# The opening of a diffusion step on one core: another order of its steps, an earlier third weight split, another share of the taps, another order of the buffers

**Trace summary.** The page is one execution under the profiler, slowest core; times in us unless marked ns, Lnnn a source line. Parts: engine busy times, 40 slices in busy tenths (PEclk is TensorE's granted clock), DMA queues, the critical chain, the costliest instruction groups (busy, mean ns, idle before and its releaser), DMA issues.

```text
span 1425.3 us, 18840 instructions
## 1 busy us (share of the span) xinstructions
PE 1356.0 (95%) x6715; PEld 1097.1 (77%) x6715; DVE 1064.8 (75%) x1350; ACT 756.0 (53%) x767; POOL 102.9 (7%) x129
## 2 busy tenths in 40 slices
PE   5999999999999989899999988999999999999997
PEld 3785457899999978678877766887888888888885
DVE  3579986433343456888888888988988888898986
ACT  3322345332222335656565545777777777777773
POOL 2001000401000000200000003600000000000003
PEclk9999999999999998999999998999999999999999
DMA  9698846999844223322212233999999999999994
GB/s 327 242 371 343 273 140 233 392 409 69 156 150 134 96 81 100 118 69 87 74 66 88 93 116 113 423 373 390 368 397 382 368 372 397 367 378 401 368 371 159
DMA packets 99210, 351.16 MB, mean 246 GB/s; under 512 B 7399, under 2 KB 51775, under 8 KB 70999
## 3 DMA queue, kind: packets, MB, share of 16 engines
q1 hardware_dynamic: 88416, 316.95, 62.6%
q0 software_dynamic: 8976, 28.65, 6.0%
q10 hardware_dynamic: 1767, 4.90, 0.9%
HBM read 326.12 MB, written 24.35 MB: 246 GB/s over the span
## 4 chain that ended last, share of the span: by engine, by line
PE 73%; DVE 11%; DMA 5%; ACT 4%; issue 4%; DVEq 0%; POOL 0%; ACTq 0%; SPq 0%; POOLq 0%
PE ps L287 20%; PE ps L289 19%; PE ps L288 19%; DMA raw<-in_ffn_w 3%; PE ps L1806 3%; DVE wl L271 3%; PE ps L1713 2%; DVE hm L1622 2%; PE ps L2052 2%; ACT wh L265 2%; PE ps L2083 2%; DVE v L1118 1%; PE ps L2056 1%; PE ps L2214 1%; PE ps L2173 1%
## 5 line engine op out<-in xcount | busy, mean ns | idle before, releaser
L271 DVE TENSOR_TENSOR wl<-raw,wh 128x2048 fp32r<-128x2048 f32 x253 | 575.7, 2290 | 130.1 <-ACT wh L265 129.2
L265 ACT ACTIVATE wh<-raw 128x2048 fp32r<-128x2048 f32 x253 | 483.8, 1916 | 294.6 <-PE ps L289 248.2
L287 PE MATMUL ps<-wh,xgh 128*128 128x512 f32 x432 | 172.1, 398 | 0.1
L289 PE MATMUL ps<-wh,xgl 128*128 128x512 f32 x432 | 169.3, 392 | 0.0
L288 PE MATMUL ps<-wl,xgh 128*128 128x512 f32 x432 | 169.1, 391 | 0.0
L287 PE MATMUL ps<-hTh,wh 128*128 128x384 f32 x480 | 164.6, 343 | 3.6 <-DVE hTl L428 2.5
L289 PE MATMUL ps<-hTh,wl 128*128 128x384 f32 x480 | 162.2, 338 | 0.0
L288 PE MATMUL ps<-hTl,wh 128*128 128x384 f32 x480 | 162.2, 338 | 0.0
L287 PE MATMUL ps<-wh,hgh 128*128 128x512 f32 x288 | 115.0, 399 | 6.3 <-DVE wl L271 3.7
L289 PE MATMUL ps<-wh,hgl 128*128 128x512 f32 x288 | 113.0, 392 | 0.0
L288 PE MATMUL ps<-wl,hgh 128*128 128x512 f32 x288 | 112.7, 391 | 0.0
(11 more groups left out here) (383 smaller groups left out, 2137.9 us busy)
## 6 DMA issues: line engine op xcount, KB each, us to landing
raw<-in_moe_w SPq DMA_DIRECT2D x180, 1024.0 KB, 6.6
raw<-in_ada_w SPq DMA_DIRECT2D x40, 1024.0 KB, 6.3
raw<-in_ffn_w SPq DMA_DIRECT2D x33, 1024.0 KB, 12.4
raw<-in_conv_pw SPq DMA_DIRECT2D x10, 1024.0 KB, 6.5
raw<-in_ada_w SPq DMA_DIRECT2D x16, 512.0 KB, 8.8
raw<-in_mla_wo SPq DMA_DIRECT2D x8, 1024.0 KB, 4.9
xs_dram<-hf POOLq DMA_DIRECT2D x14, 512.0 KB, 22.4
ys_dram<-hf POOLq DMA_DIRECT2D x14, 512.0 KB, 23.5
```

The costliest lines, as they stand in the source:

```text
L265: act.activation(wh[:, split_no(s) % HL, :], raw[:, s % RAW, :], ACT.Copy).then_inc(hi_made, 1)
L271: eng.tensor_tensor(wl[:, split_no(s) % HL, :], raw[:, s % RAW, :], wh[:, split_no(s) % HL, :], ALU.subtract).then_inc(lo_made, 1)
L287: nc.tensor.matmul(out_, sh, mh, start=start, stop=False)
L289: return nc.tensor.matmul(out_, sl, mh, start=False, stop=stop)
```

**Starting point.**

| what | value |
|---|---|
| median of 3 runs | 1425.71 us (1422.91 to 1427.46) |
| the profiled execution, its time | 1427.03 us |
| the profiled execution, its span | 1425.3 us |
| PE busy | 1356.0 us (95%) |
| DVE busy | 1064.8 us (75%) |
| ACT busy | 756.0 us (53%) |
| taps on DVE, L1118 | 180 of them, 99.0 us in all |
| share of PE in the chain that ended last | 73% |
| share of DVE in the chain that ended last | 11% |

**Reference program.**

```python
h = modulate(rms_norm(x, norm1_g), shift, scale)     # shift, scale: silu(cond) @ ada_w + ada_b
a, g = jnp.split(h @ pw1, 2, axis=-1)
u = a * jax.nn.sigmoid(g)
u = lax.conv_general_dilated(u, dw[:, None, :], ...)  # depthwise, 31 taps, for each of 1024 channels
u = jax.nn.silu(layer_norm(u + dw_b, ln_g, ln_b))
return u @ pw2
```

**Change tried.** In the opening TensorE turns the small vectors between the two halves of the first `ada_pair`, and from quarter 1 on it takes both halves of the next pair ahead of the block of the quarter; VectorE normalizes its two token groups and copies the taps before it keeps the first rows. The third chunk of `conv_pw` is split inside the opening, by ScalarE before block 6, by VectorE after block 5, instead of after the opening. Rounds 3, 4 and 5 get 2, 1 and 2 taps more, round 7 gets 3 fewer (80 in place of 78 in the rounds). Eight small tiles are declared after the large ones.

```diff
-    ROUND_TAPS = (0, 0, 14, 14, 13, 13, 12, 12)
+    ROUND_TAPS = (0, 0, 14, 16, 14, 15, 12, 9)
...
         ones = sb("ones", [P, P])
-        vT = sb("vT", [P, 80])
-        folded_in = sb("folded_in", [P, 2])
-        modv = sb("modv", [P, DEPTH, 2, 4, DK])
...
-        epsc = sb("epsc", [P, 1])
-
         gate = sb("gate", [P, 2, D])
...
             [("gains", [P, 2, 2, D], F32)])
+        vT = sb("vT", [P, 80])
+        folded_in = sb("folded_in", [P, 2])
+        modv = sb("modv", [P, DEPTH, 2, 4, DK])
...
+        epsc = sb("epsc", [P, 1])
...
             for j in blocks:
-                if j in (0, 4):
-                    make_hi(act, PW1[j // 4])
+                if j in (0, 4, 6):
+                    make_hi(act, PW1[(0, 0, 1, 2)[j // 2]])
...
-        def norm_dve(dve, step, q, between):
+        def norm_dve(dve, step, q):
             dve.wait_ge(*of_norm(q, "squares", TC, TC))
             rsqrt(step, st[:, 4:4 + TC], st[:, 0:TC], TC)
             dve.sem_inc(sem("rstd"), 1)
-            between()
...
             for r in range(1, DK):
-                if r + 1 < DK:
+                if 2 <= r < DK - 1:
                     make_hi(act, PW1[r + 1])
...
-            norm_dve(dve, step, "conv", lambda: keep_rows(0))
+            norm_dve(dve, step, "conv")
...
             dve.wait_ge(sem("dw_made"), 3)
+            keep_rows(0)
             modulation_pair(0)
...
                 split_block(dve, "conv", "conv_modulated", 2, 2 * p + 1)
+                if p == 2:
+                    make_lo(dve, PW1[2])
                 if p + 1 < QUARTERS:
                     keep_rows(p + 1)
...
-                if r + 1 < DK:
+                if 2 <= r < DK - 1:
                     make_lo(dve, PW1[r + 1])
...
-            ada_pair(0)
+            ada_pair(0, (0,))
             turn_vectors()
+            ada_pair(0, (1,))
             pe.wait_ge(sem("dw_made"), 3)
             norm_pe(pe, "conv", CONV_BANKS, (0, 1))
             turn_pair(0)
             for p in range(QUARTERS):
-                if p + 1 < QUARTERS:
-                    ada_pair(p + 1, (0,))
+                if p == 0:
+                    ada_pair(1, (0,))
+                elif p + 1 < QUARTERS:
+                    ada_pair(p + 1)
                     norm_pe(pe, "conv", CONV_BANKS, (2 * p + 2, 2 * p + 3))
                 if p % 2 == 0:
                     wait_parts(pe, PW1[p // 2])
                 open_block(2 * p)
+                if p == 0:
+                    ada_pair(1, (1,))
+                    norm_pe(pe, "conv", CONV_BANKS, (2, 3))
                 if p + 1 < QUARTERS:
-                    ada_pair(p + 1, (1,))
                     turn_pair(p + 1)
                 open_block(2 * p + 1)
```

More of the change, by code:

```diff
@@ L182, in hybrid_conv_mla_diffusion_step @@
             [("gains", [P, 2, 2, D], F32)])
+        vT = sb("vT", [P, 80])
+        folded_in = sb("folded_in", [P, 2])
+        modv = sb("modv", [P, DEPTH, 2, 4, DK])
+        modA = sb("modA", [P, DEPTH, 2, 2, DK])
+        st = sb("st", [P, 64])
+        nr = sb("nr", [P, 3, 16])
+        nri = sb("nri", [P, 2, 16], I32)
+        epsc = sb("epsc", [P, 1])
         ps = ctx.enter_context(nc.psum_tensor("ps", [P, 8, 512], F32))
```

**Predicted.** Opening, rounds and last gating bound the kernel up to 127.7 us, then TensorE's convolution and means; 3.8 us (opening) + 0.5 us (taps) = 4.3 us sooner, so 1421.4 us, range 1416.5 to 1425.5.

**Outcome.** The kernel needs nearly the same time, 0.36% less.

The changed kernel took 1420.07 us (median of 20 runs, 1416.8 to 1429.65); the kernel before took 1425.87 us beside it (20 runs). The ratio is 0.9964 with a 95% interval of 0.9951 to 0.9977, which is 0.36% or about 5 us less; the two medians lie 5.8 us apart. The profiled execution took 1420.57 us with a span of 1418.8 us; that of before had 1425.3 us.

What follows compares the result with a forecast made beforehand.

Steps and rivals of the forecast that it cites:

- The first block sooner: Opening: normalizing and copies done inside VectorE's idle time start the first block about 2 us sooner; 1.7 us kept.
- The small matmuls without their waits: Opening, later quarters: both modulation halves come early, so two or three waits of about 0.8 us go; 1.2 us counted.
- The early split of the third chunk: Opening: the split no longer follows the opening, saving about 0.9 us of waiting on TensorE; it takes 2.29 us.
- The opening in sum: Opening: earlier first block, small matmuls without waits and early split together save 3.8 us.
- The taps: Rounds: round 5 two taps more, round 7 three fewer, 0.55 us per tap; last gating another 0.5 us sooner.
- The order of the tiles: Order of the buffers in memory: counted as bringing nothing.
- The sum: Whole kernel: 3.8 us from the opening plus 0.5 us from the taps, 4.3 us, so 1421.4 us.
- The forecast slowdown: Opening to gating: early split delays last kept rows, transposes stand bare, loads no sooner; about 1430 us.

**Why the range held the time, and why the sum behind it was wrong.**

The main cause of the measured outcome, as far as the runs isolate one, is the one to which the prediction gave nothing: where the large tiles begin, which the order of the tiles moved. With the small tiles moved behind the large ones and nothing else changed, the kernel took 0.9966 times the time of before (0.9952 to 0.9981); the whole change took 0.9964. In the traces the gain stands in the expert loop, a stage of dense matmuls whose instructions the change leaves alone: one turn of it takes 52.34 us before and 52.13 us after. The loop as a whole got 1.36 us shorter with the change, and it was 1.97 us shorter with the tiles alone moved than with the shares of the taps alone changed.

The eight small tiles take 320, 8, 512, 256, 256, 192, 128 and 4 bytes for each partition; rounded up to 32 bytes each, as they are laid out, they are 1728 bytes, 13.5 times 128. Ahead of the large tiles they put these 64 bytes off a multiple of 128. A pad of 64 bytes in the kernel before, with the order kept, brought the turn to 52.16 us; the same pad in the changed kernel took the tiles off the multiple again and made the turn 53.01 us and the kernel 0.35% slower than before. So it is where the tiles begin, not their order, that counts. The matmuls of the loop that take their stationary operand, the one that is loaded into the array, from these tiles follow each other every 227 ns when the tiles stand on a multiple of 128 bytes and every 233 ns with the pad. Their other operand, the weights, is declared ahead of the small tiles and has the same place in every kernel. Why they follow each other more slowly was not measured: the load of the stationary operand takes 188 ns on average in both, and the tiles that the other engines use moved as well.

The Trainium skill (SBUF — State Buffer, Operand start alignment) states that an operand must start at a multiple of its element size, and that this is about legality, not speed. Every kernel here meets it with 4-byte elements; the speeds of 227 and 233 ns lie within it.

That the tiles alone and the whole change came out alike is luck. The mean granted clock of the runs was 0.990 on average for the tiles alone, 0.987 for the kernel before and 0.984 for the changed one, and within one kernel a lower clock goes with a longer time (the kernel before took 1421.74 and 1422.46 us in its two runs at 0.990 and 0.991, and 1426.57 us in the median of its 13 runs at 0.986). At 0.990 and 0.991, five runs with the tiles on the multiple (the tiles moved, or the kernel before padded) took 1418.28 to 1418.93 us, and five with the tiles off it (the kernel before, or with new shares of the taps) 1420.4 to 1423.16 us. Their medians are 3.2 us apart. The estimate from these runs and from the traces is therefore that the place of the tiles is worth about 3 us of the 5 to 6 us measured. The rest is what is left of the opening's gain; how much, the runs do not settle. Between the start of the column means and the expert loop, where the change leaves every instruction alone, the profiled executions took between 718.4 and 723.3 us (722.3 before, 722.2 changed), and the order of the tiles does not sort these. Part of that is the clock (from 240 to 260 us it was 0.91 on average with the third split late and 1.00 in the changed kernel), part are waits for weights: the changed kernel waits 2.27 us for a split in the dense SwiGLU where the kernel before waits 0.34.

Point by point:

- The first block sooner, by normalizing and copying the vectors inside an idle time of VectorE (1.7 us were kept for it). The waits went as described: the first transposes started at 16.27 us instead of 18.81, and the second small matmuls at 29.43 instead of 31.61. But two of the kernels with the old opening had these at 29.9 us, as their first block ran at full clock. The order is worth 0.5 us against those and 2.2 us against the profiled execution of before. The second is like with like, as the changed kernel too ran its first block at the lower clock (0.50 from 24 to 28 us).
- The small matmuls without their waits (1.2 us were counted). With the third split moved back behind the opening, the way from the second to the last small matmuls took 15.58 us, against 17.9 us with the old order: the mechanism is right and worth 2.3 us. In the changed kernel itself it took 17.88 us, as the last wait came back larger.
- The early split of the third chunk (0.9 us were counted for it, with a cost of its 2.29 us on VectorE alone). This step failed. The split waits for its chunk, which lands only at 42.4 us, and holds back the last kept rows; TensorE waited 2.17 us, and soon after some ten of its matmuls followed each other every 0.32 us instead of 0.17. With that split alone moved back behind the opening, the convolution started 3.21 us sooner (1.08 us of it stood ahead of the split, in the clock of the first block) and the kernel took 0.9940 times the time of before, the lowest median of all. Between the second and the last small matmuls, the early split ate the 2.3 us that the new order had won.
- The opening in sum (3.8 us). It was too large: the seventh load was issued 2.45 us sooner than in the profiled execution of before. With the old shares of the taps, the changed kernel starts its convolution 2.79 us sooner than the kernel before (124.95 for 127.74), and only 0.91 us sooner than the kernel with the tiles alone moved (125.86), whose first block ran at full clock.
- The taps (0.5 us). This held: 0.50 us in the changed kernel and 0.52 us in the one before.
- The order of the tiles (nothing). This step failed most: 2.0 us in the expert loop of the traces, about 3 us by the estimate above.
- The sum. It gave 1421.4 us for a measured 1420.07 because two misses stood against each other: the early split took 2.3 us where it was counted to bring 0.9, and the tiles brought 2 to 3 us that were not counted. That is luck.
- The forecast slowdown, where the early split holds back the last kept rows, was half right: it happened, at 2.3 us, but the new order and the place of the tiles outweighed it.

The clock moved the profiled executions as much as the change did. In the kernel before the first block's matmuls followed each other every 0.32 us and its convolution's first six took 3.39 us; with the tiles alone moved, the same instructions ran the block every 0.17 us and the six in 2.28 us. With the pad alone both were slow again (one matmul of the first block every 0.32 us, convolution 59.74 us to the means). Waits before the convolution of 2.72 us in the kernel before and 2.84 us in the padded one were followed by half the clock, waits of 2.80 us (changed kernel, old taps) and 2.85 us (tiles alone) were not. The length of the wait alone does not decide it. So of the 4.93 us by which the means came sooner, the 1.64 us in the convolution are the clock's and not shown to be the change's. The Trainium skill (TensorE: Matmul & The Clock Gate, What's actually happening) states that the gate's watch runs freely and does not begin anew with a kernel, so that the moment of the rise varies. The traces agree: the same old opening ran its first block at full clock, 0.17 us for each matmul, in two kernels and at half of it, 0.32 us, in two.

**What to carry to other kernels.**

Know where each large tile begins: small odd-sized tiles declared ahead of it can move it off a multiple of 128 bytes, and here this cost 0.2 to 0.9 us in each turn of 52 us of dense matmuls that take their stationary operand from it. Declare the small tiles last, or pad, and measure it, as only four places were tried. Before a step is moved ahead in an engine's order, look at when its data land: a split placed ahead of its chunk's landing holds up everything behind it. And judge a gain of a few us in an opening against more than one execution, since the clock alone moved the same opening by 1.7 us.

**What the runs showed of the hardware that was not expected.**

- The place of a tile changes TensorE's pace. In the built programs the large tiles stand 128 (changed), 384 (before, padded), 320 (before) and 192 bytes (changed, padded) behind a multiple of 512; the expert turns took 52.13, 52.16, 52.33 and 53.01 us. The first two are multiples of 128, and both are 128 behind a multiple of 256, so the runs do not tell these two rules apart; of the two that are 64 off, one costs 0.2 us and the other 0.9, which the runs do not explain.
- It showed where the tile is the stationary operand. In the rounds of the convolution module, where the same part of the memory holds the moving operand, matmuls followed each other every 0.17 to 0.18 us in the kernel before and after alike.
- In the opening of the changed kernel a wait of 2.17 us was followed by some 4 us at a mean granted clock of 0.61, while waits of 2.80 and 2.85 us were followed by no fall in two other traces: the length of the wait alone does not decide it.
